# One 384-column product added to each long run of TensorE products, to a gate tile of each head of block one and to routed tiles

**Profile.** One profiled execution on the slowest core, in us unless ns is written; L12 is line 12 of the kernel. 1 busy time (PEld: TensorE's weight loads), 2 busy tenths in 40 slices (PEclk: granted clock), 3 DMA queues, 4 the chain that ended last, 5 costly groups with the idle time before them and its releaser, 6 DMA issues.

```text
span 4184.8 us, 82601 instructions
## 1 busy us (share of the span) xinstructions
PE 4055.4 (97%) x33866; PEld 4006.7 (96%) x33866; DVE 2362.8 (56%) x3414; ACT 2064.4 (49%) x3097; POOL 33.4 (1%) x61
## 2 busy tenths in 40 slices
PE   7999999999999998999999999999999999999998
PEld 6999999999999998999999999999999999999998
DVE  5655565454444456544665666897854454444444
ACT  5554554455555444445554444447754444444443
POOL 0000000000000000000000000000000000000000
PEclk9999999999999999999999999999999999999999
DMA  4545555545555554443434444555555555655553
GB/s 171 175 168 172 172 181 182 180 152 188 183 187 184 181 193 154 169 164 122 146 137 165 167 151 138 177 190 173 181 191 189 182 190 202 209 201 175 186 186 125
DMA packets 111183, 726.00 MB, mean 173 GB/s; under 512 B 11296, under 2 KB 11424, under 8 KB 29184
## 3 DMA queue, kind: packets, MB, share of 16 engines
q1 hardware_dynamic: 105904, 701.55, 48.7%
q0 software_dynamic: 5072, 21.50, 1.6%
HBM read 712.52 MB, written 10.49 MB: 173 GB/s over the span
## 4 chain that ended last, share of the span: by engine, by line
PE 95%; DVE 2%; ACT 2%; issue 1%; DMA 0%; DVEq 0%; SPq 0%; ACTq 0%
PE ps L489 19%; PE ps L494 19%; PE ps L490 19%; PE ps L542 9%; PE ps L544 9%; PE ps L549 9%; PE ps L572 1%; PE ps L969 1%; PE ps L607 1%; PE ps L515 1%; PE ps L516 1%; PE ps L517 1%; PE ps L625 1%; DVE tmp L1647 1%; ACT wh L1029 1%
## 5 line engine op out<-in xcount | busy, mean ns | idle before, releaser
L1588 DVE TENSOR_TENSOR wl<-raw,wh 128x1024 fp32r<-128x1024 f32 x1328 | 1616.8, 1225 | 1584.3 <-ACT wh L1029 1579.7
L1029 ACT ACTIVATE wh<-raw 128x1024 fp32r<-128x1024 f32 x1328 | 1401.1, 1059 | 1847.2 <-PE ps L542 656.4
L489 PE MATMUL ps<-x,wh 128*128 128x256 f32 x6784 | 1648.6, 283 | 41.6 <-DVE x L1641 25.1
L490 PE MATMUL ps<-x,wh 128*128 128x256 f32 x6784 | 1633.2, 281 | 0.0
L489 PEld LDWEIGHTS ps<-x,wh 128*128 128x128 f32 x6784 | 1290.8, 190 | 51.2 <-issue 44.8
L490 PEld LDWEIGHTS ps<-x,wh 128*128 128x128 f32 x6784 | 1289.1, 190 | 0.6
L494 PE MATMUL ps<-x,wl 128*128 128x256 f32 x6784 | 934.5, 281 | 2.5 <-DVE wl L1588 2.5
L494 PEld LDWEIGHTS ps<-x,wl 128*128 128x128 f32 x6784 | 857.9, 190 | 2.8 <-DVE wl L1588 2.8
L542 PE MATMUL ps<-xkh,wh 128*128 128x256 f32 x3328 | 802.1, 281 | 29.1 <-DVE xkl L1599 27.2
L544 PE MATMUL ps<-xkl,wh 128*128 128x256 f32 x3328 | 801.5, 281 | 0.0
L542 PEld LDWEIGHTS ps<-xkh,wh 128*128 128x128 f32 x3328 | 634.2, 191 | 30.1 <-issue 30.1
(11 more groups left out here) (338 smaller groups left out, 2188.0 us busy)
## 6 DMA issues: line engine op xcount, KB each, us to landing
raw<-in_w_in SPq DMA_DIRECT2D x184, 1024.0 KB, 4.9
raw<-in_expert_u SPq DMA_DIRECT2D x128, 1024.0 KB, 4.9
raw<-in_expert_v SPq DMA_DIRECT2D x128, 1024.0 KB, 4.9
raw<-in_w_ffn_gate SPq DMA_DIRECT2D x44, 1024.0 KB, 4.8
raw<-in_w_ffn_up SPq DMA_DIRECT2D x44, 1024.0 KB, 4.8
raw<-in_w_ffn_down SPq DMA_DIRECT2D x44, 1024.0 KB, 4.9
raw<-in_w_out SPq DMA_DIRECT2D x32, 1024.0 KB, 4.8
raw<-in_w_branch SPq DMA_DIRECT2D x16, 1024.0 KB, 5.1
```

The costliest lines, as they stand in the source:

```text
L489: begin(mm(o, wh[:, j, c], x_h[:, kc, :], start=kc == 0, stop=False), kc % 8 == 0)
L490: mm(o, wh[:, j, c], x_l[:, kc, :], start=False, stop=False)
L1029: f(wh[:, u % 4, 0:width], raw[:, ring, c:c + width], ACT.Copy).then_inc(*k.up("hi"))
L1588: v.tensor_tensor(wl[:, u % 4, 0:width], raw[:, ring, c:c + width], wh[:, u % 4, 0:width].bitcast(F32), ALU.subtract).then_inc(*k.up("lo"))
```

**Old kernel.**

| | before |
|---|---|
| median of 3 runs | 4118.73 us (4117.86 to 4138.91) |
| span of the profiled execution | 4184.8 us |
| TensorE products busy | 4055.4 us, 97% |
| VectorE busy | 2362.8 us, 56% |
| ScalarE busy | 2064.4 us, 49% |
| mean DMA rate | 173 GB/s |
| mean granted TensorE clock | 0.984 |

**Computes.**

```
u = rms_norm(h, norm_mix);  z = u @ w_in                     # block one: branches a, b, c, d and their gates
mixed = sum(gates[:, :, n] * (branches[n] @ w_branch[n]));   h = h + mixed @ w_out
v = rms_norm(h, norm_ffn)
h = h + (silu(v @ w_ffn_gate) * (v @ w_ffn_up)) @ w_ffn_down # D_FF = 5632
...                                                          # block two: dilated and sparse attention,
h = h + mix @ w_out_2                                        # a cross attention to a memory, and peer():
q = xn @ w_pq;  s1, s2 = scores against sub keys;  top 16 of each, top 16 of their sums -> eid, g
a = gelu(einsum('nd,ned->ne', xb, u_tab[eb]));  out = einsum('ne,ned->nd', a * gb, v_tab[eb])
```

**Patch.** A helper `wide` multiplies a 128 x 128 block of `wh` that is in use with the first 384 of the 512 columns of the last activation slice (its high part and half of its low part), into a bank that nobody reads. One such product is put into the second half of the first `rows` of each `residual` (out, down, out2, xo, v0, v1), into one tile at the start of ffn, pq, u0 and u1, into the second gate tile of each of the twelve heads of block one, and into each of the 32 routed tiles. The first turn of the ffn and u1 loops is written out ahead of the loop for this.

```diff
--- before.py
+++ after.py
@@ -477,7 +477,11 @@
                 if fresh and kc % 4 == 0:
                     pe.wait_ge(*fresh[kc // 4])
 
-            def tile_T(b, reader="a", x_h=xh, x_l=xl):
+            def wide(j, b):
+
+                mm(ps[:, b, 0:384], wh[:, j, 0:P], x2[:, 15].rearrange("p s t -> p (s t)")[:, 0:384], start=True, stop=True)
+
+            def tile_T(b, reader="a", x_h=xh, x_l=xl, spare=None, spare_at=1):
 
                 reserve(b)
                 o = reg(b)
@@ -488,6 +492,9 @@
                         c = slice(kc % 8 * P, (kc % 8 + 1) * P)
                         begin(mm(o, wh[:, j, c], x_h[:, kc, :], start=kc == 0, stop=False), kc % 8 == 0)
                         mm(o, wh[:, j, c], x_l[:, kc, :], start=False, stop=False)
+                    if spare is not None and kc0 == 8 * spare_at:
+                        reserve(spare)
+                        wide(j, spare)
                     low()
                     for kc in range(kc0, kc0 + 8):
                         c = slice(kc % 8 * P, (kc % 8 + 1) * P)
@@ -518,9 +525,9 @@
                         kc += 1
                     m.then_inc(*k.up(f"full_v{b}"))
 
-            def fill_gate(j):
-
-                tile_T(0 if j % 2 else 1)
+            def fill_gate(j, spare=None):
+
+                tile_T(0 if j % 2 else 1, spare=spare, spare_at=0)
 
             def fill_mix(n, q):
 
@@ -538,7 +545,8 @@
                     for t in range(t0, t0 + 8):
                         o = ps[:, t // 2, (t % 2) * T:(t % 2 + 1) * T]
                         c = slice(t % 8 * P, (t % 8 + 1) * P)
-
+                        if first and t == 14:
+                            wide(j, 7)
                         begin(mm(o, wh[:, j, c], xkh[:, x, :], start=first and t % 2 == 0, stop=False,
                                  skip_group_check=True), t % 8 == 0)
                         mm(o, wh[:, j, c], xkl[:, x, :], start=False, stop=False, skip_group_check=True)
@@ -651,7 +659,7 @@
                 staged(0)
                 for m in range(2):
                     qk(2 + m, qs[:, 0], ks[:, 0], 64 * m, 64 * m + 64)
-                fill_gate(4 * h + 1)
+                fill_gate(4 * h + 1, 7)
                 fill_gate(4 * h + 2)
                 pe.wait_ge(*k.next("normed"))
                 turn_probs([0])
@@ -719,7 +727,7 @@
                 staged(0)
                 for hh in range(2):
                     qk(2 + hh, qs[:, 0], ks[:, 1 + pair // 2], 64 * hh, 64 * hh + 64)
-                fill_gate(4 * pair + 1)
+                fill_gate(4 * pair + 1, 7)
                 fill_gate(4 * pair + 2)
                 pe.wait_ge(*k.next("normed"))
                 turn_probs([0, 1])
@@ -743,7 +751,11 @@
             sum_squares()
             normed_x()
             marks["ffn"] = k.n["full_v4"], k.n["full_v5"]
-            with k.loop("ffn", pe, FT // 2):
+            for f in range(2):
+                reserve(4 + f)
+                tile_T(f, spare=None if f else 7)
+                tile_T(4 + f, "v")
+            with k.loop("ffn", pe, FT // 2 - 1):
                 for f in range(2):
                     reserve(4 + f)
                     tile_T(f)
@@ -973,12 +985,12 @@
                 marks["route", n] = k.n[f"full_v{b}"]
 
             for h in range(8):
-                tile_T(0)
+                tile_T(0, spare=None if h else 7)
                 tile_T(1)
                 if h:
                     keys_of(h - 1)
             for c in range(HALF):
-                tile_T(c % 2)
+                tile_T(c % 2, spare=7 if c == 1 or c >= ROUTE_ROW else None, spare_at=int(c == 1))
                 if c == 0:
                     staged(1)
                     keys_of(7)
@@ -993,7 +1005,9 @@
                     for t in range(2):
                         route(2 * (c - ROUTE_ROW) + t)
             residual("v0", HALF)
-            with k.loop("u1", pe, 8):
+            for b in range(8):
+                tile_T(b % 2, spare=None if b else 7)
+            with k.loop("u1", pe, 7):
                 for b in range(8):
                     tile_T(b % 2)
             residual("v1", HALF)
```

**Outcome.** The kernel needs nearly the same time, 0.42% less.

| | before | after |
|---|---|---|
| median of 20 runs each | 4131.71 us | 4116.24 us |
| lowest to highest | 4109.14 to 4178.78 us | 4109.92 to 4121.98 us |
| span of the profiled execution | 4184.8 us | 4113.3 us |

The ratio is 0.9958, 95% interval 0.9939 to 0.9978: 0.42% faster, where 1.6% had been forecast (4052 us). The median moved by 15 us, the spans of the two traces by 71.5 us. The table holds the reason for the gap already: the times of before spread over 70 us, those of after over 12, and the lowest of each are within 1 us.

The account below looks back on a forecast made before the run. TensorE was taken to bound the kernel, by the pace of its 256-column products. 83 + 3 - 2 - 9 = 75 us gave 4044, set to 4052 us because some runs may miss the switch; 8 chances in 10 for 4032 to 4108.

Parts of the forecast that it names:

- The two paces, and that the wide product brings the quick one: 256-column TensorE products follow each other at 117.9 or 113.3 ns; a 384-column product may switch slow to quick.
- a wider product leaves the weight load behind it more time: Reason offered why a 384-column product on TensorE may switch the pace; no size given.
- The sum of 75 us: Whole predicted gain: 83 us from long runs plus 3 from gate tiles, less 2 for routed tiles and 9 for wide products.
- 18,048 products of slow long runs at 4.6 ns, 83 us: Gain in ffn, both u and both v runs, pq and out2, if all turn from slow to quick.
- 3 for the gate tiles: Gain of 3 us in gate tiles, kept small because the score products before them switch the pace anyway.
- less 2 and 9: 2 us off because only some 33 of 48 products per routed tile follow quickly; 9 us for 54 wide products.
- out and down are quick already and win nothing: The long runs out and down were taken to be in the quick pace already, gain zero.
- The price of a wide product: Each of 54 added products costs 1.5 times 113.3 ns of TensorE time, 9 us in all.
- Routed tiles and gate tiles: Gate tiles win 3 us; in 32 routed tiles some 33 of 48 products can follow quickly, 2 us off the gain.
- A wide product that spoils a quick run: Strongest slower case: no switch, 9 us paid, and down's 2,112 products lose 4.6 ns each, 10 us: 4138 us.

**Why the forecast of 4052 us was wrong, and what the runs showed.**

**The cause of the measured 0.42%.** The unchanged kernel's long runs of 256-column products go at one of two paces, 117.8 or 113.3 ns a product, and for ffn, out2, pq, v0 and u1 the same code was slow in one execution and quick in another. The change does not speed up a kernel that is always slow; it takes this chance away, because a 384-column product at the start of a run brings the quick pace or leaves it. The trace that the forecast was read from, with a span of 4184.8 us, had ffn, out2, pq, u0, v0, u1 and v1 slow; a second trace of the same code had only v1 and the half of u0 with the routed tiles slow, and a span of 4122.3 us. Timed without a profile, the unchanged kernel took 4109 to 4179 us, median 4131.7, the changed one 4110 to 4122, median 4116.2. So in a typical execution most runs must have been quick already, and only the rest could be won; that is read from the times, as only these two executions of it have a trace.

**The two paces, and that the wide product brings the quick one: right.** All seven slow stretches that met a 384-column product were quick behind it, and every long run of the changed kernel is at 113.3 ns behind its wide product. In two more traces, one with 44 of the wide products left out and one with only that of v1 left out, 11 of 11 slow stretches were quick behind one. The width is what does it. With the same 54 products at 256 columns the times spread as before (4114 to 4159, median 4138.4); at 128 columns they were at 4193, with ffn, down, v0, u1 and v1 all slow. The reason that the forecast gave, that a wider product leaves the weight load behind it more time, is not shown. A 128-column product should leave less time, as the next product began 57 to 61 ns after it, and it brought the quick pace 24 times of 28.

**The sum of 75 us: close for the one execution that was traced, wrong for the kernel that was timed.** It had counted 18,048 products of slow long runs at 4.6 ns, 83 us, plus 3 for the gate tiles, less 2 and 9. The spans of the two traces differ by 71.5 us. The step that failed is the one that subtracted those 75 us from 4118.7, a median to which the slow paces of that trace did not belong. That median of three times was itself 13 us under the median of 20. The sign was on the page: 4184.8 us of span against timed runs of 4118 to 4139. In the traced executions since, the time was 1.7 to 2.6 us above the span; a trace 46 to 67 us longer than the kernel's timed runs is a trace of an unusual execution. The forecast had the right idea, and did not follow it. It said that something other than data put the engine from one pace to the other, and then took the stretches in which that had happened for fixed ("out and down are quick already and win nothing"). In the second trace of the unchanged kernel ffn, pq, v0 and u1 were quick too.

**The size that follows, as an estimate.** The fastest of 29 further executions of the unchanged kernel took 4106 us; none so fast has a trace, so that it had few slow stretches is assumed. The median of 4131.7 is 26 us above that, where the forecast had counted 83 us of slow long runs. Less 9 us for the wide products, 17 us are left; 15 were measured. Put the other way, 15 us gained and 9 paid are 24 us, about 5,400 products at 4.5 ns in place of 18,048.

**The price of a wide product: right.** Forecast at 170 ns, 9 us for 54. In the trace the next product begins 170 ns after it in the quick pace, and with each issued twice the lower seven of twelve executions took 10 us more. The Trainium skill ("TensorE: Matmul & The Clock Gate", Back-to-back issue gap) gives N / 2.4 + 2.5 ns for products of N columns by themselves at the full clock; an estimate by that formula is 162.5 ns for 384 columns and 109.2 for 256. The traces show 170 and, for 256, 113.3 or 117.8, each with its weight load, so here the measured spacing is 4 to 9 ns above the formula and decides.

**Routed tiles and gate tiles: nothing to be won, as far as the runs can tell.** The forecast gave the routed tiles (half of u0, with small products between them) a little more than the price of their wide products, and the gate tiles 3 us. With the 44 wide products of the routed and gate tiles left out and ten kept, the kernel took 4114.1 us (ratio to before 0.9960, against 0.9958 with all 54). In 180 us of routed tiles the quick pace brought 5 more products than the slow one once the 24 wide ones are taken off. What the twelve in the gate tiles bring by themselves was not measured. Behind the last of them, at the end of block one's mixers, TensorE stayed slow with the change and without it (851 and 852 products in 100 us, 885 at the quick pace), a long run that the change leaves out.

**A wide product that spoils a quick run: did not occur.** That had been the forecast's way to a slower kernel, 4138 us. 47 of 47 wide products that met the quick pace in the changed kernel left it as it was. A short product does throw it back, 26 times of 26.

**Open.** What in TensorE keeps the two paces apart. In both, the weight load of a product starts one product ahead, and nothing is waited for; the traces show the spacing and no reason. The Trainium skill says, in the section named above, that the spacing of products in a real kernel "is set by *both* ops", the load and the product. That fits a pace that depends on how the two streams stand to each other and that a product of another length shifts, but it is argued, not shown. Open too is why five of twelve executions with each wide product issued twice took 4137 to 4155 us (in the one trace, of a faster execution, one pair of the seven that met the slow pace left it slow), and whether v1 was what was slow in the three executions of twelve, at 4126 to 4129 us, in which its wide product alone had been left out.

**What to carry to other kernels.**

Before costing a change from a trace, set the traced execution's span beside the timed runs: if it does not belong among them, or if the timed runs spread widely (here 70 us of 4132 over 20 runs, but only 21 over the first three), the trace shows one draw, and a pace read from it need not be the pace of the median. In a long unbroken run of equal products, read the distance between starts rather than the busy share. A single product half as long again, at the start of each long run, made the quick pace dependable here for 170 ns, and 44 more in shorter stretches brought nothing that could be measured; where a product shorter than its neighbours stands in such a run, look at the pace behind it.

**What the runs showed of the hardware.**

- At the full granted clock, 256-column float32r products, each with its own weight load, go at 113.3 or 117.8 ns in every unbroken run of these traces. A pace once taken held through whole long runs, over loop turns and changes of bank: 290 us of v0 at 2465 products, or at 2562.
- What a lone product of another width does to the pace: 384 columns, slow to quick 7 times of 7, quick kept 47 of 47 in the changed kernel, and 11 of 11 and 52 of 52 in two more traces. 256 columns: no change, 54 of 54. 128 columns: quick to slow 26 of 26, slow to quick 24 of 28.
- The pace of a long run is not always set by the code. Two executions of the same kernel had spans of 4184.8 and 4122.3 us at the same mean granted clock (0.984 and 0.985), with ffn at 3908 products in 460 us in one and 4061 in the other. The end of block one's mixers was slow in both (852 products in 100 us).
